# Values of two gated recurrences projected with tokens on partitions instead of features

## What was changed

Groups 3 and 4 (v1 and i2) are projected with the tokens as the stationary operand and 512 weight columns moving. A slot of `wst` then holds two slices of 128 weight rows by 512 columns in place of eight slices by 128 columns. The 32 sample tokens go in four products of 128 columns, one per head, to four quarters of the partitions. The results lie with tokens on partitions; ScalarE copies v1 to `tok`, and VectorE multiplies i2 by its sigmoid into `tok`. The transposes of the values and their copies are gone. The keys' transposes use other banks, and the transposes of the embedding rows come one chunk later.

```diff
+        def w_rows(j):
+            return wst[:, j].rearrange("p c n -> p (c n)").rearrange("p (k n) -> p k n", k=2)
...
+                if i // G in ROW_GROUPS:
+                    j = i % G
+                    src = w[0, 2 * j * P:(2 * j + 2) * P, c0 - j * P:c0 - j * P + G * P].rearrange("(k p) n -> p k n", p=P)
+                    sp.dma_start(w_rows(j), src).then_inc(w_loaded[j], 16)
+                    return
...
-            copy_groups(3, 4)
+            act.wait_ge(z_done, 4 * G)
+            act.copy(tok[:, 0:TT, 0:BANK], ps[:, Z_BANK[3]:Z_BANK[3] + TT, :])
+            act.copy(v_smp[:, 0], ps[:, Z_BANK[3] + TT, 0:P]).then_inc(z_copied, G)
...
-            copy_groups(4, 5)
-            act.wait_ge(z_copied, LATE)
-            act.activation(acc[:, 0:G, :], z_i2, ACT.Sigmoid).then_inc(sig_ready, 1)
+            act.preload_act_table_set("sigmoid_and_others")
+            act.wait_ge(z_done, LATE)
+            act.activation(i2_sig[:, 0:TT * BANK], ps[:, Z_BANK[4]:Z_BANK[4] + TT, :].rearrange("p b n -> p (b n)"), ACT.Sigmoid)
+            act.activation(i2_sig[:, TT * BANK:TT * BANK + P], ps[:, Z_BANK[4] + TT, 0:P], ACT.Sigmoid).then_inc(sig_ready, 1)
...
-            for g in range(1, LOOP_G):
+            for g in range(1, 3):
                 for j in range(G):
                     pe.wait_ge(w_loaded[j], 16 * (g + 1))
...
+            def project_rows(g, k):
+
+                w = w_rows(k // 2)[:, k % 2, :]
+                for t in range(TT):
+                    mm(ps[:, Z_BANK[g] + t, :], aT[:, k, t * P:(t + 1) * P], w, k == 0, k == KD - 1)
+                for h in range(G):
+                    ins = mm(ps[h * S:(h + 1) * S, Z_BANK[g] + TT, 0:P], aT[:, k, L:T], w[:, h * P:(h + 1) * P], k == 0, k == KD - 1)
+                if k % 2:
+                    ins.then_inc(z_done, 1)
...
+            for g in ROW_GROUPS:
+                if g == 4:
+                    pe.wait_ge(z_copied, 3 * G)
+                for k in range(KD):
+                    if k % 2 == 0:
+                        pe.wait_ge(w_loaded[k // 2], 16 * (g + 1))
+                    project_rows(g, k)
...
-            pe.wait_ge(v_ready, 1)
-            for t in range(TT):
-                pe.wait_ge(ke_copied, t + 1)
-                for c in range(HEADS):
-                    ins = pe.transpose(ps[:, 2 * t + c // 4, (c % 4) * P:(c % 4 + 1) * P], z_v[:, c, t * P:(t + 1) * P], ident[:])
-                ins.then_inc(vt_done, 1)
-            pe.wait_ge(ke_copied, NT)
-            for i in range(2):
-                for j in range(4):
-                    ins = mm(ps[j * S:(j + 1) * S, 4, i * P:(i + 1) * P], z_v[:, 4 * i + j, L:T], ident[:], True, True)
-            ins.then_inc(vt_done, 1)
...
+            dve.tensor_tensor(tok[:, 0:TT, BANK:D], ps[:, Z_BANK[4]:Z_BANK[4] + TT, :],
+                              i2_sig[:, 0:TT * BANK].rearrange("p (t n) -> p t n", t=TT), ALU.mult)
...
-            for t in range(TT):
-                dve.wait_ge(vt_done, t + 1)
-                dve.tensor_copy(tok[:, t, :], ps[:, 2 * t:2 * t + 2, :].rearrange("p b n -> p (b n)")).then_inc(v_copied, 1)
```

More of the change, by code:

```diff
@@ L152, in build @@
         q1, k1, q2 = z_qk[:, 0:PAIRS, :], z_qk[:, PAIRS:2 * PAIRS, :], z_qk[:, 2 * PAIRS:HEADS, :]
-        z_v, z_i2 = z_vg[:, 0:HEADS, :], z_vg[:, GH:HEADS, :]
+        z_v = z_vg[:, 0:HEADS, :]
         z_g = z_vg[:, HEADS:2 * HEADS, :]
@@ L174, in build @@
         acc = sb("acc", [P, KD, T])
+        i2_sig = acc[:].rearrange("p c t -> p (c t)")
         s0 = sb("s0", [P, 2, SB, P])
@@ L305, in build @@
         v_ready = sem("v_ready")
-        vt_done = sem("vt_done")
-        v_copied = sem("v_copied")
         ke_done = sem("ke_done")
@@ L406, in build @@
         LATE = LOOP_G * G
+        KEPT = LATE - G
+        ROW_GROUPS = (3, 4)
         Z_BANK = (0, 0, 0, 4, 0)
+        KEND_BANK = (3, 5, 7)
+        LATE_BANK = (3, 4, 0, 1)
         SQ0 = 2
@@ L772, in _ @@
             pool.wait_ge(smask_loaded, 16 * 4)
-            pool.wait_ge(v_copied, NT)
+            pool.wait_ge(z_copied, 4 * G)
+            pool.wait_ge(v_ready, 1)
             for i in range(2):
@@ L871, in _ @@
             for i in range(G):
-                copy_late(i, (6, 7, 0, 1)[i])
+                copy_late(i, LATE_BANK[i])
                 if i == 1:
@@ L876, in _ @@
                         copy_att(h)
-            act.wait_ge(z_copied, LATE + G)
+            act.wait_ge(z_copied, KEPT + G)
             act.wait_ge(v_ready, 1)
@@ L916, in _ @@
             heads_rinv(HEADS // 4 - 1)
-            act.wait_ge(z_copied, NZ)
+            act.wait_ge(z_copied, NZ - G)
             act.activation(z_g[:, GH:HEADS, :], z_g[:, GH:HEADS, :], ACT.Sigmoid).then_inc(sig_ready, 1)
@@ L1159, in _ @@
             ins.then_inc(gs_done, 1)
-            for g in range(1, LOOP_G):
+            for g in range(1, 3):
                 for j in range(G):
                     pe.wait_ge(w_loaded[j], 16 * (g + 1))
[L1163 to L1166, removed]
+                    pe.wait_ge(z_copied, (g - 1) * G + j + 1)
                     project_chunk(j, aT, Z_BANK[g])
+            def project_rows(g, k):
[6 more added lines that the diff above has]
+                    ins.then_inc(z_done, 1)
+            pe.wait_ge(gs_bias, 1)
+            for g in ROW_GROUPS:
[5 more added lines that the diff above has]
+                    project_rows(g, k)
             pe.wait_ge(small_loaded, 16 * 2)
             pe.wait_ge(ple_loaded, 16 * 3)
[L1171 to L1175, removed]
             def late_product(i, bank, c):
@@ L1190, in _ @@
             pe.wait_ge(qk_ready, 1)
-            pe.wait_ge(z_copied, LATE)
+            pe.wait_ge(z_copied, KEPT)
             for t in range(TT):
                 for u in range(KU):
-                    ins = pe.transpose(ps[:, 2 * t + u // 4, (u % 4) * P:(u % 4 + 1) * P], e_end[:, u, t * P:(t + 1) * P], ident[:])
+                    ins = pe.transpose(ps[:, KEND_BANK[t] + u // 4, (u % 4) * P:(u % 4 + 1) * P], e_end[:, u, t * P:(t + 1) * P], ident[:])
                 ins.then_inc(ke_done, 1)
@@ L1197, in _ @@
                 for j in range(4):
-                    ins = mm(ps[j * S:(j + 1) * S, 4, i * P:(i + 1) * P], e_end[:, unit(4 * i + j), L:T], ident[:], True, True)
+                    ins = mm(ps[j * S:(j + 1) * S, KEND_BANK[TT], i * P:(i + 1) * P], e_end[:, unit(4 * i + j), L:T], ident[:], True, True)
             ins.then_inc(ke_done, 1)
-            pe.wait_ge(pT_copied, 1)
-            project_late(0, 6)
-            pe.wait_ge(v_ready, 1)
-            for t in range(TT):
-                pe.wait_ge(ke_copied, t + 1)
-                for c in range(HEADS):
-                    ins = pe.transpose(ps[:, 2 * t + c // 4, (c % 4) * P:(c % 4 + 1) * P], z_v[:, c, t * P:(t + 1) * P], ident[:])
-                ins.then_inc(vt_done, 1)
-            pe.wait_ge(ke_copied, NT)
-            for i in range(2):
-                for j in range(4):
-                    ins = mm(ps[j * S:(j + 1) * S, 4, i * P:(i + 1) * P], z_v[:, 4 * i + j, L:T], ident[:], True, True)
-            ins.then_inc(vt_done, 1)
-            project_late(1, 7)
-            pe.wait_ge(v_copied, NT)
+            pe.wait_ge(ke_copied, 1)
+            project_late(0, LATE_BANK[0])
+            pe.wait_ge(v_ready, 1)
+            for c in range(PLE // P):
+                for t, (t0, n) in enumerate(tiles):
+                    ins = pe.transpose(ps[:, c, t0:t0 + n], p_tok[0:n, t, c * P:(c + 1) * P], ident[0:n, 0:n])
+            ins.then_inc(pT_done, 1)
+            project_late(1, LATE_BANK[1])
+            pe.wait_ge(ke_copied, NT)
+            pe.wait_ge(pT_copied, 1)
+            pe.wait_ge(z_copied, KEPT + 1)
             for u in range(PAIRS):
@@ L1231, in _ @@
                 mm(ps[r, b, L:T], e_k[:, u, L:T], e_q[:, u, L:T], True, True).then_inc(att_done, 1)
-            pe.wait_ge(z_copied, LATE + 2)
+            pe.wait_ge(z_copied, KEPT + 2)
             k = 0
@@ L1255, in q_decayed @@
                 return qb_pad[:, unit(h), h % 2, :] if h < GH else e_b[:, unit(h), :]
-            pe.wait_ge(z_copied, LATE + G)
+            pe.wait_ge(z_copied, KEPT + G)
             for i in range(2):
@@ L1332, in _ @@
             two_heads(0)
-            pe.wait_ge(z_copied, LATE + 5)
+            pe.wait_ge(z_copied, KEPT + 5)
             project_late(5, 0)
@@ L1337, in _ @@
             two_heads(2)
-            pe.wait_ge(z_copied, LATE + 6)
+            pe.wait_ge(z_copied, KEPT + 6)
             project_late(6, 0)
@@ L1348, in _ @@
             head_sums(0)
-            pe.wait_ge(z_copied, LATE + 7)
+            pe.wait_ge(z_copied, KEPT + 7)
             project_late(7, 0)
             two_heads(6)
-            pe.wait_ge(z_copied, NZ)
+            pe.wait_ge(z_copied, NZ - G)
             head_sums(1)
@@ L1882, in _, with copy_kend @@
             ins.then_inc(qk_ready, 1)
-            dve.wait_ge(pT_done, 1)
[L1884 to L1898, removed]
```

(19 more changed lines are left out.)

## The program it belongs to

```python
z = a @ w_in                                   # (tokens, 1024) @ (1024, D_IN)
q1, k1, v1, g1, r1, q2, f2, i2, g2 = jnp.split(z, splits, axis=-1)
...
i2h = jax.nn.silu(i2)
# in chunks of 64 tokens, per head:
o_intra = jnp.einsum('bnhcs,bnshv->bnchv', att, v)
u = jnp.einsum('bnchk,bnchv->bnhkv', k_end, v)      # contracts over tokens
s = decay[..., None] * s + u
o_inter = jnp.einsum('bnchk,bnhkv->bnchv', q * jnp.exp(b), s_prev)
```

## Baseline

| | before |
| --- | --- |
| time, median of 3 | 1174.62 us (1174.17 to 1174.96) |
| profiled execution | 1175.96 us, span 1173.8 us |
| TensorE busy | 1111.9 us (95%) |
| VectorE, ScalarE busy | 304.1, 190.9 us (26%, 16%) |
| chain that ended last | PE 57%, DMA 42%, ACT 1% |
| DMA | 437.90 MB, mean 373 GB/s |
| granted TensorE clock, mean | 0.992 |

### Profiler output for the unedited kernel

One profiled execution on the slowest core, in us unless ns is written; L12 is line 12 of the kernel. 1 busy time (PEld: TensorE's weight loads), 2 busy tenths in 40 slices (PEclk: granted clock), 3 DMA queues, 4 the chain that ended last, 5 costly groups with the idle time before them and its releaser, 6 DMA issues.

```text
span 1173.8 us, 12271 instructions
## 1 busy us (share of the span) xinstructions
PE 1111.9 (95%) x5262; PEld 546.1 (47%) x5263; DVE 304.1 (26%) x575; ACT 190.9 (16%) x346; POOL 20.6 (2%) x45
## 2 busy tenths in 40 slices
PE   9999999999999999999998899999989999989997
PEld 6777676444444443333333333444334343433356
DVE  3155742312221231112111221122112111212135
ACT  3152151111111111111111111111111111101133
POOL 3003000000000000000000000000000000000000
PEclk9999999999999999999999999999999999999999
DMA  9463799899999999999999999999999999999941
GB/s 240 126 167 86 230 313 391 314 422 411 425 412 429 427 428 428 428 428 427 427 427 435 428 428 430 428 428 430 428 430 429 430 432 430 429 430 422 427 198 42
DMA packets 77904, 437.90 MB, mean 373 GB/s; under 512 B 6220, under 2 KB 54616, under 8 KB 56856
## 3 DMA queue, kind: packets, MB, share of 16 engines
q1 hardware_dynamic: 74224, 434.01, 90.3%
q10 hardware_dynamic: 3304, 2.55, 0.8%
q0 software_dynamic: 320, 0.53, 0.2%
HBM read 432.35 MB, written 4.72 MB: 372 GB/s over the span
## 4 chain that ended last, share of the span: by engine, by line
PE 57%; DMA 42%; ACT 1%; issue 0%; DVE 0%; DVEq 0%
PE ps L1093 55%; DMA ring<-in_w_gu 29%; DMA ring<-in_w_dn 7%; DMA late_pair<-in_w_dn 2%; DMA ring<-in_w_ple_gate 2%; PE ps L1558 1%; DMA tok<-in_x_prompt 0%; PE ps L1114 0%; PE ps L1393 0%; PE ps L1720 0%; PE ps L1595 0%; PE ps L1207 0%; PE ps L1194 0%; ACT aT L956 0%; ACT tok L1074 0%
## 5 line engine op out<-in xcount | busy, mean ns | idle before, releaser
L1093 PE MATMUL ps<-ring,aT 128*64 128x512 f32 x976 | 218.8, 602 | 14.8 <-DMA ring<-in_w_gu 13.4
L1093 PE MATMUL ps<-ring,s 128*64 128x512 f32 x912 | 203.7, 599 | 15.5 <-DMA ring<-in_w_gu 15.5
L1093 PE MATMUL ps<-ring,wst 128*64 128x512 f32 x768 | 172.7, 595 | 15.5 <-DMA ring<-in_w_dn 15.5
L2093 DVE TENSOR_SCALAR wst<-ps 128x512 f32<-128x512 f32 x32 | 22.1, 692 | 459.4 <-PE ps L1093 459.4
L1093 PEld LDWEIGHTS ps<-ring,aT 128*64 128x64 f32 x976 | 69.6, 138 | 151.7 <-issue 130.0
L1093 PEld LDWEIGHTS ps<-ring,s 128*64 128x64 f32 x912 | 63.5, 138 | 144.1 <-issue 118.5
L1093 PEld LDWEIGHTS ps<-ring,wst 128*64 128x64 f32 x768 | 55.1, 137 | 125.2 <-issue 111.9
L1093 PE MATMUL ps<-aT,wst 128*128 128x288 f32 x384 | 97.6, 410 | 0.0
L989 ACT ACTIVATE wst<-wst 128x512 f32<-128x512 f32 x32 | 20.2, 630 | 472.5 <-DVE wst L2093 472.5
L1093 PE MATMUL ps<-sel,tok 128*128 128x256 f32 (+1 forms) x432 | 93.4, 358 | 0.0
L1093 PEld LDWEIGHTS ps<-aT,wst 128*128 128x128 f32 x384 | 71.6, 190 | 21.6 <-issue 1.2
(11 more groups left out here) (271 smaller groups left out, 696.9 us busy)
## 6 DMA issues: line engine op xcount, KB each, us to landing
ring<-in_w_gu SPq DMA_DIRECT2D x30, 4096.0 KB, 22.0
ring<-in_w_gu SPq DMA_DIRECT2D x58, 2048.0 KB, 22.1
ring<-in_w_dn SPq DMA_DIRECT2D x47, 2048.0 KB, 26.6
late_pair<-in_w_dn SPq DMA_DIRECT2D x15, 2048.0 KB, 26.7
late_pair<-in_w_gu SPq DMA_DIRECT2D x9, 2048.0 KB, 18.1
wst<-in_w_in SPq DMA_DIRECT2D x28, 512.0 KB, 4.0
ring<-in_w_ple_gate SPq DMA_DIRECT2D x4, 1024.0 KB, 26.5
ring<-in_state_hgrn SPq DMA_DIRECT2D x4, 512.0 KB, 6.1
```

The lines of the kernel that those rows point to most:

```text
L1093: return pe.matmul(o, lhsT, rhs, start=start, stop=stop, skip_group_check=True)
L2093: dve.tensor_scalar(gbuf, ps[:, gu_bank(e, 0), :], SWIGLU_LIMIT, None, ALU.min).then_inc(gate_ready, 1)
```

## Measured

Run time stayed within half a per cent, up by 0.26%.

| | before | after |
| --- | --- | --- |
| time, median of 20 | 1175.28 us (1173.41 to 1176.70) | 1178.48 us (1176.10 to 1180.26) |
| ratio | | 1.0026, 95% interval 1.0020 to 1.0032 |
| TensorE busy, matrix part (profiled execution) | 1111.9 us | 1116.2 us |

The kernel became slower by 0.26%, 3.1 us of 1175.28 (2.4 to 3.8 by the interval). The profiled execution after took 1177.56 us with a span of 1175.4 us; its difference from the one before (1.6 us) is smaller than that of the medians, and single spans differ by more than the change does. The front part repeats far better, so it is read from there.

What follows compares the result with a forecast made beforehand. TensorE was taken to bound the kernel where the change acts. Removing 2.4 us and adding 3.9 us for tile changes gave +1.5 us, so 1176.1 us, 8 times in 10 between 1173.0 and 1178.5 us.

Steps and rivals of the forecast that it cites:

- TensorE bounds the stretch, and the end follows: Front part: TensorE binds; its work releases the first expert-weight loads, so gains or losses reach the end about one for one.
- Removed: 2.41 us: Sixteen value transposes and eight small sample products, 100.64 to 103.05 us, go from TensorE's path: 2.41 us saved.
- The products cost what they did, by columns: Two projection groups: per slice, long products 1.72 us plus four side-by-side sample products 0.22 us, together 1.94 us as before.
- The price of the visit: Each of sixteen slices: 0.13 us entering and 0.14 us leaving 32-column tiles, 4.3 us, of which 3.9 us expected to stay.
- The allowance of 0.4 us for what the long products might hide: Two projection groups: of 4.3 us for changing tiles in sixteen slices, only 3.9 us was expected to stay.
- The strongest way to the other side: Two projection groups: entry and exit both hide behind the 512-column products, groups cost what they did; kernel takes 1172.2 us.
- Other waits: Front part: VectorE's copies of the values go too, but the path does not wait for them; no size given.

Runs made afterwards that it cites:

- 5 visits: Changed kernel with sample products gathered across slots and both groups, so TensorE visits the 32-column tiles 5 times, not 16: 1174.04 us, ratio 0.9985 to the kernel before.

## Review

### Why the prediction was right, and which term was too small

**The main cause.** The change takes 2.4 us of transposes from TensorE and adds 5.2 us to the two projection groups, because each of the 16 slices now goes over to 32-column tiles and back, at 0.335 us a visit, 5.4 us in all; the products themselves became 0.2 us cheaper. A visit is one stay of the engine on those tiles. With the sample products of two slices put together, the same products with 8 visits in place of 16, the two groups took 33.53 us in place of 36.21 us, and the kernel was level with the one before (ratio 1.0001, 0.9992 to 1.0010). With 5 visits it was faster than before (0.9985, 0.9974 to 0.9997).

**The forecast and the result.** Forecast was 1176.1 us (1173.0 to 1178.5), 1.5 us above the time before; measured were 1178.48 us, at the very edge of the range, and 3.1 us above the kernel before. The direction and the mechanism were right, the size was not: the sum gave half of the rise. Of the 2.4 us between forecast and result, 0.7 us are the time before itself (1174.62 us from three executions when the forecast was made, 1175.28 us from twenty), and the rest is the rise. That the time lies inside the range, by 0.02 us, is luck as much as merit. The likeliest case given (within 0.2%, 0.51) was not the one that came; the one that came, slower by over 0.2%, had 0.32.

**TensorE bounds the stretch, and the end follows.** Right. The chain shows only TensorE from 24.81 to 114.27 us in the changed kernel. In the changed kernel with 5 visits, with 8, as it is with 16, and with the transposes put back, shifts of the front part, up to the first attention product, of -0.92, +0.08, +2.76 and +5.23 us went with -1.8, +0.1, +3.1 and +4.6 us at the end. That TensorE's work lets the expert weights' loads go shows in an early one of them, which was issued 2.76 us later when the front part lost 2.76 us.

**Removed: 2.41 us.** Right. The same number of transposes and small products put back in the changed kernel took 2.42 us and delayed the attention products by 2.47 us.

**The products cost what they did, by columns.** Right. Taking 0.335 us a visit out of 36.21 us leaves 30.85 us, 1.93 us a slice, against 1.94 us before. Four long records at 0.43 us are 1.71 us, so the four sample products cost 0.22 us. A visit with twice the small products lasted 0.57 us in place of 0.35 us, again 0.22 us for four of them: they do run side by side in their column quarters.

**The price of the visit: the term that was too small.** The prediction read 0.14 us on leaving the small tiles and 0.13 us on entering them, 4.3 us for sixteen slices, and then took off 0.4 us for what the long products might hide. Measured were 0.335 us a visit. It has three parts: 0.09 us before the small products begin, 0.13 us while they run, and 0.11 us on the first long record behind them, which takes 0.70 us in place of 0.59. The prediction had the second part right and the first somewhat too large, because it took the transposes at 0.107 us by their columns where they start 0.109 us apart. The third part it left out, and that is the step that failed: 0.11 us, sixteen times, is 1.7 us. The allowance of 0.4 us for what the long products might hide had no row behind it, and nothing was hidden: the small products start 0.09 us late behind a product of 0.43 us and 0.09 us late behind a transpose of 0.11 us. All three parts stood in the trace before (0.09, 0.13 and 0.10 us at its one visit behind the value transposes; there the first record of the chunk behind took 0.51 us and the later ones 0.41). Term for term: 5.4 us for the visits in place of 3.9, less 0.2 us on the products, less 2.4 us removed, is 2.8 us, and the front part shows 2.76.

**The strongest way to the other side**, entry and exit hidden behind the long products, is what the loads rule out. Behind a product of 512 columns the weight load for the 32-column tile starts 0.95 us after the load before it, when the last long product is through; loads of the same tile follow at 0.43 us, while the product before still runs. The Trainium skill states in "TensorEngine Tiling (Array Packing)", section "Tiling Modes", under the key properties, that a change of tiling mode, as opposed to a change of tile within a mode, drains the engine. The traces here agree: the idle time before the weight load is 0.76 us where the mode changes, and 0.24 us in the kernel whose sample products use 128x128 tiles throughout; the eight loads inside a visit, over four 32-column tiles, take 0.16 us together. The price that the runs give is 0.34 us for a pair of changes around float32 products of 512 and 128 columns.

**Other waits.** They held back nothing: no wait on VectorE or ScalarE came into the chain in the changed stretch.

### What to carry to other kernels

When a rewrite needs products of another tile shape beside the main ones, count how often the engine changes between shapes, not only the columns, and put the odd-shaped products together: the same 192 records took 36.21, 33.53 or 32.44 us with 16, 8 or 5 visits. The price can be read before the change from any place where the shapes alternate, but it has three parts and all have to be read: the late start of the odd-shaped products, their own stretch against their columns, and the first record behind them, which here was 0.1 us longer than its like. Merged rows hide the last part. How long the product ahead is did not matter here: 0.09 us behind 0.43 us as behind 0.11 us. A saving that turns a layout for free (here 2.4 us of transposes) can be less than a small price paid once for every slice of the contraction (here 16 times 0.335 us).

### What the runs showed that was not expected

The price of a visit does not depend on how many products it holds: it was 0.335 us when sixteen visits of 8 records became eight of 16, and 0.343 us when they became five of 16 to 32. And the wait for it has no releaser in the profile: it stands as "issue" before the weight load, and not as idle time on the matrix part, which reads as busy in every slice of the stretch.
